# Four weight tiles moved from a multiple of 64 bytes to 32 bytes behind one, in a two-block fp32 network on one core

## What was changed

The first of the two `wh` tiles, and the first `wl` tile, begin 32 bytes later than a multiple of 64, and the two buffers of each stand 8,256 bytes apart instead of 8,192, so all four tiles lie at 32 behind a multiple of 64. The reserved room grows by 192 bytes for each pair, so `direct`, `hh`, `hl`, the constants and everything behind `AREA` stand 384 bytes further on, which leaves their place within 64 bytes as it was. No instruction is added, removed or put in another order.

```diff
     stage = [at(f"stage{i}", [128, 2048], F32, o + 8192 * i) for i in range(2)]
     o += 16384
-    wh = [at(f"wh{i}", [128, 2048], F32R, o + 8192 * i) for i in range(2)]
-    o += 16384
-    wl = [at(f"wl{i}", [128, 2048], F32R, o + 8192 * i) for i in range(2)]
-    o += 16384
+    wh = [at(f"wh{i}", [128, 2048], F32R, o + 8256 * i + 32) for i in range(2)]
+    o += 16576
+    wl = [at(f"wl{i}", [128, 2048], F32R, o + 8256 * i + 32) for i in range(2)]
+    o += 16576
     DIRECT = o
```

## The program it belongs to

```python
def swiglu(h, w1, w3, w2):
    return (jax.nn.silu(h @ w1) * (h @ w3)) @ w2

x = x + 0.5 * m_l[2] * swiglu(modulate(rms_norm(x, norm1_w), m_l[0], m_l[1]), w1, w3, w2)      # and the same for ctx
y_l, y_c = token_mixing(...)      # h @ w_in, retention and GLA scans, ... @ w_out
x = x + m_l[5] * y_l
x = x + 0.5 * m_l[8] * swiglu(modulate(rms_norm(x, norm3_w), m_l[6], m_l[7]), ...)
...
# second block: h @ w_in, the mLSTM or the attention, ... @ w_out, for each of its two layers
```

## Where the time went without the edit

| | |
|---|---|
| median of three runs | 2572.14 us (2570.34 to 2574.15) |
| span of the profiled execution | 2573.7 us; the three runs' own times: 2574.15, 2572.14 and 2570.34 us |
| TensorE matmuls busy | 2532.9 us, 98% of the span |
| TensorE weight loads busy (beside the matmuls) | 2027.6 us, 79% |
| VectorE / ScalarE / GpSimd busy | 50% / 32% / 9% |
| chain that ended last | 91% TensorE, 5% VectorE, 2% ScalarE |
| granted TensorE clock, mean | 0.991 |
| splitting of the weights | ScalarE L385 267.3 us, VectorE L393 326.1 us, 155 instructions each |

### Its profile

One profiled execution on the slowest core, in us unless ns is written; L12 is line 12 of the kernel. 1 busy time (PEld: TensorE's weight loads), 2 busy tenths in 40 slices (PEclk: granted clock), 3 DMA queues, 4 the chain that ended last, 5 costly groups with the idle time before them and its releaser, 6 DMA issues.

```text
span 2573.7 us, 31059 instructions
## 1 busy us (share of the span) xinstructions
PE 2532.9 (98%) x13030; PEld 2027.6 (79%) x13030; DVE 1299.5 (50%) x2065; ACT 825.6 (32%) x1172; POOL 229.8 (9%) x186
## 2 busy tenths in 40 slices
PE   7999999999999999999999999999999999999999
PEld 4888888888757878888888787887787788687766
DVE  6665443426346766767747333322432332476663
ACT  3211112125243354232224323122222312245663
POOL 0100001002111002000000110110210101210001
PEclk9999999999999999999999999999999999999999
DMA  7344333312112112555522110210111021011001
GB/s 293 116 134 156 132 145 119 127 50 82 58 42 66 50 50 83 184 184 182 180 94 87 50 41 17 74 66 17 52 64 50 17 82 66 17 67 66 34 34 49
DMA packets 45114, 223.55 MB, mean 87 GB/s; under 512 B 4736, under 2 KB 6960, under 8 KB 30128
## 3 DMA queue, kind: packets, MB, share of 16 engines
q1 hardware_dynamic: 43008, 215.24, 23.6%
q10 hardware_dynamic: 1968, 6.34, 0.7%
HBM read 219.46 MB, written 2.10 MB: 86 GB/s over the span
## 4 chain that ended last, share of the span: by engine, by line
PE 91%; DVE 5%; ACT 2%; issue 1%; POOL 0%; DMA 0%; SPq 0%; DVEq 0%; ACTq 0%; POOLq 0%
PE ps L447 41%; PE ps L444 13%; PE ps L1547 8%; PE ps L422 3%; PE ps L3596 3%; PE ps L3141 3%; PE ps L2942 2%; PE ps L1248 2%; PE ps L867 1%; PE ps L3713 1%; PE ps L3812 1%; PE ps L3836 1%; DVE wl L393 1%; PE ps L2532 1%; PE ps L2068 1%
## 5 line engine op out<-in xcount | busy, mean ns | idle before, releaser
L393 DVE TENSOR_TENSOR wl<-stage,wh 128x2048 fp32r<-128x2048 f32 (+2 forms) x155 | 326.1, 2104 | 507.6 <-ACT wh L385 507.6
L447 PE MATMUL ps<-hh,wh 128*128 128x512 f32 x1120 | 443.7, 396 | 0.0
L447 PE MATMUL ps<-hl,wh 128*128 128x512 f32 x1120 | 443.3, 396 | 0.0
L447 PE MATMUL ps<-hh,wl 128*128 128x512 f32 x1120 | 442.2, 395 | 0.0
L385 ACT ACTIVATE wh<-stage 128x2048 fp32r<-128x2048 f32 (+2 forms) x155 | 267.3, 1724 | 457.0 <-PE ps L447 334.8
L447 PEld LDWEIGHTS ps<-hh,wl 128*128 128x128 f32 x1120 | 211.4, 189 | 49.3
L447 PEld LDWEIGHTS ps<-hh,wh 128*128 128x128 f32 x1120 | 211.4, 189 | 48.7 <-issue 1.2
L447 PEld LDWEIGHTS ps<-hl,wh 128*128 128x128 f32 x1120 | 211.5, 189 | 47.7 <-issue 1.2
L641 DVE CUSTOM_DVE_ANT_0 left<-direct,cond_rows,vecs 128x1024 bf16<-128x1024 f32 x168 | 207.0, 1281 | 0.0
L444 PE MATMUL ps<-hh,wh 128*128 128x256 f32 x688 | 195.9, 285 | 1.2 <-DVE m_X L2966 1.2
L444 PE MATMUL ps<-hh,wl 128*128 128x256 f32 x688 | 195.0, 283 | 0.0
(11 more groups left out here) (608 smaller groups left out, 4719.8 us busy)
## 6 DMA issues: line engine op xcount, KB each, us to landing
stage<-wts SPq DMA_DIRECT2D x110, 1024.0 KB, 4.8
direct<-wts SPq DMA_DIRECT2D x104, 512.0 KB, 4.4
stage<-wts SPq DMA_DIRECT2D x24, 768.0 KB, 4.3
stage<-wts SPq DMA_DIRECT2D x22, 512.0 KB, 3.3
group<-wts SPq DMA_DIRECT2D x6, 512.0 KB, 6.4
first<-wts SPq DMA_DIRECT2D x6, 512.0 KB, 9.7
x<-xin SPq DMA_DIRECT2D x4, 512.0 KB, 7.6
group<-wts SPq DMA_DIRECT2D x2, 1024.0 KB, 9.6
```

What stands on the lines that cost most here:

```text
L393: dve.tensor_tensor(l[:, 0:w], stage[m % 2][:, 0:w], h[:, 0:w].bitcast(F32), SUB).then_inc(*w_low.up(m))
L447: i = pe.matmul(bank[b[f]][:, :], w[:, k, cols], s[:, k, LAT], start=st, stop=en, skip_group_check=True)
```

## Forecast, written ahead of the run

TensorE was taken to bound the kernel almost everywhere. From 2572.1 us, -8 for pairs, +5.6 where the weights move and -1 for the rest gave about 2568.5 us, range 2559 to 2581.

## On the chip

Change in run time: +0.36%.

The changed kernel took 2583.05 us (median of 8 runs, 2577.83 to 2585.73) beside 2573.14 us for the kernel before (8 runs, 2566.82 to 2576.00). The ratio is 1.0036, with a 95% interval of 1.0024 to 1.0048: slower by 0.36%, about 9 us. The profiled execution spans 2581.5 us.

The account below looks back on a forecast made before the run.

Parts of the forecast that it names:

- What bounds the kernel: Whole kernel: TensorE bounds it almost everywhere, only its pitch moves the end; weight splitting on ScalarE and VectorE has slack.
- If this belongs to the moving operand, as I think: Lone 512-column matmuls: misaligned uh, ul take 233.3 ns against 226.8; charged only where wh and wl move.
- the +5.6 us: L1547, where wh and wl move: 864 matmuls at 6.5 ns more each, +5.6 us.
- Pairs of 256 and 512 columns, -8 us: hh and hl over misaligned weights: 3 ns cheaper each over 4128 matmuls, at most -12 us, counted as -8.
- the quick pitch of hh over the weights of the third chunk: First SwiGLU: hh and hl over misaligned third took 173.3 ns each, against 176.3 over aligned wh and wl.
- The other side, 2579 us: Rival: operands of unlike placement cost 6.5 ns; some 2200 lone hh-over-wh matmuls +14 us, uh about -4, kernel about 2579 us.

Follow-up runs that it names:

- the first experiments: Changed kernel with its tiles' 32 bytes taken back, ratio 1.0054 to the kernel before; changed kernel with hh and hl moved 32 bytes too, ratio 1.0034.

## Looking back

### Why the prediction was wrong

The change cost 9.9 us between the medians because the 2,976 lone 512-column matmuls over hh, hl and the attention's activations at the same place (the value products among them, in which the weights move) went from a pitch of 226.8 to about 231.6 ns, some +14 us. Lone means one such matmul after another; pairs are 256 and 512 columns in turn. Distance is the weight tile's address less the activation tile's, modulo 256 bytes. The kernel before has its activations (hh, hl) and its four weight tiles at distance 0. There a lone 512-column fp32r matmul with its own weight load follows the last one after 226.7 ns; at every other distance tried (with matmuls alone 4, 16, 32, 48, 64, 96, 128, 192, 224 and 240 bytes) after 229.0 to 234.3 ns. The change broke that twice, by the 32 bytes (and 8,256 between buffers) and by the 384 bytes by which it pushes the activations, and either alone is enough. What the lone matmuls lost was in part given back by the pairs, -1.7 us, and by the hidden activations of the SwiGLU layers (uh, ul), -1.2 us. With the tiles left where they were and everything behind them pushed by 256 bytes, the kernel took the time of the one before (ratio 1.0000, interval 0.9984 to 1.0016). Pushed by 384 bytes with the tiles at multiples of 128, it took 16.2 us more (1.0060). The 32 bytes alone, with a push of 256, cost 20.0 us (1.0080).

**What bounds the kernel.** That TensorE's pitch decides was right: VectorE and ScalarE split the chunks as fast as before (2103 ns and 1725 ns each, against 2104 and 1724), and the loss sits in stages by their count of lone matmuls.

**"If this belongs to the moving operand, as I think."** This is the step that failed. The 233.3 ns of uh over aligned weights was read as the price of a moving operand away from a multiple of 64. It is the price of the distance between the two operands: with matmuls alone, moving at 32 over weights at 0 took 233.3 ns, moving at 0 over weights at 32 took 233.2, and both at 32 took 227.0. So the stationary weights cost as much as a moving tile would, and hh over wh went to 231.6 ns where the prediction left it at 226.8. Over 2976 such matmuls, 4.8 ns is +14 us, against the +5.6 us that were booked for the value products alone, the 864 in which the weights are the moving operand.

**The shift of 384 bytes was not looked at.** It was passed over because it keeps places within 64 bytes. The distance that counts has a period of 256, and 384 is 128 more than that. In the kernel that keeps only this shift in effect (pushed by 384 bytes, all four tiles at multiples of 128), a lone matmul of hh took 232.4 ns.

**Pairs of 256 and 512 columns, -8 us.** In the first SwiGLU they fell from 176.7 to 174.4 ns, 1824 x 2.3 = -4.2 us; those of uh rose from 173.3 to 174.9, 648 x 1.6 = +1.0 us; 1152 in the mLSTM rose from 173.4 to 174.7, +1.5 us. So -1.7 us, not -8. The reading behind the term was unsound: the quick pitch of hh over the weights of the third chunk, which stand 32 bytes away, was put down to their address. With the four weight tiles themselves put 32 bytes from hh and nothing else altered within 256 bytes, all 1,824 matmuls in pairs over them in the first SwiGLU stayed at 176.6 ns. And hh over the third chunk, at the same 32 bytes, took 173.3 ns in five kernels and 176.6 in two others, each of which differs from a quick one only in where the weight tiles of other products stood. The kernel before had the counterexample too: in its mLSTM hh over aligned weights ran for three stretches of over 380 matmuls at 173.3 to 173.4 ns, with the granted clock at 1.00 (timeline; 372 matmuls between the two starts):

```profile
1690.98 0.28 PE L444 MATMUL ps<-hh,wh 128*128 128x256 f32 x1
...
1755.46 0.28 PE L444 MATMUL ps<-hh,wh 128*128 128x256 f32 x1
```

In its shorter stretches such pairs took up to 177.5 ns. That the pairs of the first SwiGLU did gain in the changed kernel is luck as far as the prediction goes, since its reason for it does not hold.

**The sum.** Lone products +14.1, uh's lone products -1.2 (828 at about -1.5 ns), pairs -1.7: +11.2 us, beside 9.9 us measured between the medians. The same count gives +20.0 where 20.0 were measured for the 32 bytes alone, and about +18 where 16.2 were measured for the shift of 384. For the changed kernel with only its 32 bytes taken back it gives 18 where 12.2 were measured (interval 9.5 to 18.3). The pitch of the second SwiGLU, 5.4 ns more than before, does not hold for all lone matmuls there: start by start over the two profiles they lost 11.5 us, 3.9 ns each. So the count is good to some microseconds, not to one.

**The other side, 2579 us.** The prediction's rival, that the 6.5 ns belong to operands of unlike placement, whichever it is, was the right mechanism with the wrong period. Within 64 bytes uh over wh would have become alike and won 4 us back; within 256 its distances are 64, 128 and 192, and it won about 1. Its 2579 us are the forecast's 2568.5 with +14 for the lone matmuls and -4 for uh. Against it the lone matmuls, value products included, came to 14.1 us instead of 19.6, uh to -1.2 instead of -4, and the pairs to -1.7 instead of -8. The first miss lowers the time, the other two raise it, and the time came out at 2583 us, above that case and just above the range.

The Trainium skill, in TensorE: Matmul & The Clock Gate, Part 1, gives back-to-back matmuls N / 2.4 GHz plus about 2.5 ns, 215.7 ns for 512 columns. No run of lone matmuls here is that short: the best is 226.7 ns, with float32r operands and a new weight load before each. The same page of the Trainium skill (Part 2, Step-by-step) says that TensorE reads moving and stationary operand through two independent ports, and the Trainium skill's SBUF — State Buffer, "SBUF: two separate sides", says that TensorE never waits on anyone. The runs agree in so far as the pitch needs no other engine to rise. But the two operands of TensorE are not indifferent to each other's address: 6.6 ns by distance alone with no other engine at work, and there the measurement decides.

Two things stay open. Why a distance that is no multiple of 256 bytes costs is not shown; that weight load and moving stream collide in the memory is only a guess, which no run here tests. And what makes a run of pairs settle at 173.3 or at 176.6 ns was not found: it is not the distance of its own operands alone.

### What to carry to other kernels

Where TensorE loads new fp32r weights for every matmul and 512-column matmuls follow one another, keep weight and activation tiles a multiple of 256 bytes apart, step between buffers and skipped room included, and look at every tile that an edit pushes, not only at those that it names. Other types and weights that stay loaded were not tried, and pairs of 256 and 512 columns do not follow this rule. Read the pitch from start times (or a run of the chain divided by its count), because mean durations moved by at most 3 ns where the pitch moved by 5. A pitch seen at one placement tells of a pair of operands: before charging it to one of them, find a row where only that one is moved, or time matmuls alone, for which two groups of 22 us were enough here.

### What the hardware showed that was not expected

The pitch of lone 512-column matmuls by distance between weights and moving tile, with nothing else running: 0 bytes 226.7 ns, 32 bytes 233.2, 64 bytes 233.3, 96 bytes 234.3, 128 bytes 232.4, 192 bytes 229.0, 256 bytes 226.8. The whole kernels repeat it: 233.3 ns at 32 bytes, 234.3 at 96 and 232.4 at 128. The absolute place did not matter where it was tried: both tiles at 32 gave 227.0 and both at 64 gave 227.1. It is enough that one of the two weight tiles is displaced: with only the low part moved by 32, where one matmul in three reads it, the mean was 233.1 ns.

In pairs of 256 and 512 columns, with nothing else running, 32 bytes have the opposite sign: 16.95 us for 96 at distance 0, 16.64 with the weights 32 bytes on, which is 3.3 ns less a matmul where the lone ones lose 6.6. At 64 bytes nothing is gained (16.94 us). Matmuls of 256 columns alone took 11.51 us for 96 at distance 0, and 11.31 or 11.36 with one operand 32 bytes on. In the whole kernel the gain of the pairs at 32 bytes was not seen (176.6 ns in the first SwiGLU).

Runs of one kernel spread by some 10 us, and part of that goes with the granted clock: beside the first experiments the kernel before took 2565.07 us at a mean of 0.996 and 2580.59 us at 0.989. In the kernel before, the tiny matmuls ahead of an mLSTM value product were followed by about 4 us at a granted clock of 0.62 and 0.53, mostly the lower level of 1.2 GHz; in the changed kernel it stayed at 2.4 GHz in the same place, though not in all: another value product of the changed kernel took 19.65 us, at a mean of 0.85. Stretches of the kernel before, then of the one after (stretch in us; its length; busy time and count of PE, PEld, DVE, ACT and POOL; granted clock; DMA share; GB/s):

```profile
1868.00:1871.00 3.00, 3.00 (x29) 2.96 (x28) 2.22 (x4) 1.91 (x1) 0.00 (x0) 1.00 0.11 46
1871.00:1873.00 2.00, 2.00 (x9) 1.62 (x9) 1.93 (x4) 0.00 (x0) 0.00 (x0) 0.62 0.00 0
1873.00:1875.00 2.00, 2.00 (x7) 1.55 (x6) 1.83 (x7) 0.00 (x0) 0.00 (x0) 0.53 0.53 176
```

```profile
1874.00:1877.00 3.00, 3.00 (x26) 2.86 (x25) 1.61 (x4) 1.91 (x1) 0.00 (x0) 1.00 0.27 115
1877.00:1880.00 3.00, 3.00 (x19) 2.60 (x19) 2.86 (x6) 0.00 (x0) 0.00 (x0) 1.00 0.00 0
```

The 72 value products there took 18.05 us before and 16.89 us after, although each was slower by its pitch. The four such pieces of the mLSTM took 73.3 us before and 72.7 after, where the pitch alone (16.37 to 16.66 us in a piece at full clock) would have added 1.2. This chance of the two profiled executions is about as large as what lies between the 7.8 us of their spans and the 9.9 us of the medians; that it is the whole of it is not shown.
